# One transfer for the constants, x ahead of the weights, 34 matmuls on zeros at the start, and another sequence of units in a decoder layer on eight cores

### What is the reference?

```python
z = x @ W_in                      # conv: B, C, u; attention: q, k, v; indexer: qi, ki, wi; two gates
y_a = B * causal_depthwise_conv3(C * u)
ki = layer_norm(ki, g, b)
score = sum_h wi[h] * relu(qi[h] @ ki.T)          # causal; each query keeps its 256 best keys
y_b = softmax attention of q, k, v over the kept keys        # 8 heads of 64, 2 kv heads
mix = (sigmoid(gA) * (y_a @ P_a) + sigmoid(gB) * (y_b @ P_b)) @ W_o
h = layer_norm(alpha * x + mix)
out = layer_norm(alpha * h + relu(h @ W_up)**2 @ W_down)
```

### Which lines change?

The eight constants come in one packed transfer of SyncE. 34 matmuls on a zeroed tile, into a PSUM region that nothing reads, stand ahead of TensorE's first projection. `xl 0` stands ahead of `w_kw` in the list of units; the loads of w_qi, w_q, w_k and w_v become units of their own. The projections and gates wait for the four pieces of x one by one between their matmuls (the first, `ki`, still waits for all four). The planner has other durations for some parts, another set of leads, and a further term (`NUDGE`) for each job. The gates' weights wait for all projections rather than those of block 3, and the first two tiles of the second norm wait for ScalarE's last two of the first.

```diff
 
 RING = 6
+WARM = 34
 GROUP = 2
 
...
-    return [(kind, j, 3) for kind in ("qi", "q") for j in range(4)] + [("ki", 3), ("kit", 3), ("k", 3), ("v", 3)]
+    return [(kind, j, m) for kind in ("qi", "q") for j in range(4) for m in range(4)] + [(kind, m) for kind in ("ki", "kit", "k", "v") for m in range(4)]
 
 
...
-    units = [("const",), ("load", "w_kw"), ("xl", 0), ("load", "w_qi"), ("load", "w_q"), ("xl", 1), ("xl", 2), ("xl", 3)]
+    units = [("const",), ("warm",), ("xl", 0), ("load", "w_kw")] + [("lqi", j) for j in range(4)] + [("lq", j) for j in range(4)]
+    units += [("load", "w_k"), ("load", "w_v"), ("xl", 1), ("xl", 2), ("xl", 3)]
     units += proj_units(0) + index_units(1) + proj_units(1) + bisect_units(1)
     for p in range(2, PAIRS + 1):
         units += index_units(p)
...
-    return n / 2400 + 0.005
+    return n / 2400 + 0.0026
 
 
...
-        part("sp", 3.5, lag=6.0)
-        part("dve", 4.0)
+        part("sp", 1.6, lag=3.0, mb=0.12)
+        part("dve", 1.9)
+    elif kind == "warm":
+        part("pe", 2.0 + WARM * 0.24)
     elif kind == "xl":
-        part("pool", 2.2 if u[1] == 0 else 0.9, lag=2.0, mb=1.0)
+        part("pool", 4.5 if u[1] == 0 else 2.1, lag=3.0, mb=1.2)
     elif u == ("load", "w_kw"):
-        part("pool", 0.6, lag=2.0, mb=0.15)
-    elif u == ("load", "w_qi"):
-        part("pool", 2.2, lag=2.0, mb=1.0)
+        part("pool", 0.8, lag=2.0, mb=0.18)
+    elif kind in ("lqi", "lq") or u in (("load", "w_k"), ("load", "w_v")):
+        part("pool", 0.55, lag=2.0, mb=0.3)
     elif kind == "ki":
         m = u[1]
...
-        part("pe", 8 * mm(512), [("pool", ("xl", m)), ("pool", ("load", "w_qi" if kind == "qi" else "w_q"))] + free, take=[u])
+        weights = ("load", "w_" + kind) if kind in ("k", "v") else ("l" + kind, u[1])
+        part("pe", 8 * mm(512), [("pool", ("xl", m)), ("pool", weights)] + free, take=[u])
         after = [("pe", u)] + free
         if kind == "v":
             after.append(("dve", ("const",)))
         part("any", (0.8, 1.0) if kind == "v" else evict_us(512), after, frees=[u])
-    elif u == ("load", "w_q"):
-        part("pool", 3.2, lag=2.0, mb=1.5)
     elif kind == "dw":
         i = u[1]
...
 DMA_RATE = 0.18
 WITH_PAIR = {2: (("attention", (0,)), ("attention", (3,))), 3: (("projections", (2,)),), 4: (("attention", (2,)),), 5: (("projections", (3,)),)}
 AFTER_PAIRS = (("attention", (1,)), ("gates", ()), ("convolution", ()))
-LEAD = {"sc": 40, "ixa": 150, "rl": 150, "ixb": 150, "ga": 300, "gb": 300, "q": -600, "k": -600, "v": -600, "qi": -300, "ki": 5, "kn": 5, "kit": 5, "pp": -20, "wo": -40, "lh": 10, "ln": 10, "nb": 10, "hT": 10, "pre": -5, "gw": 40, "up": -5}
+LEAD = {'bis': 966, 'cb': -1237, 'cc': 1901, 'const': 2552, 'cu': -1051, 'cw': 4864, 'dn': 1880, 'down': 1437, 'dw': -1323, 'ga': -1120, 'gb': -1125, 'gl': 2226, 'gs': 1736, 'gw': 538, 'hT': -289, 'hr': 4210, 'ixa': 418, 'ixb': -572, 'ixe': 638, 'k': -3046, 'ki': 1640, 'kit': 4801, 'kn': 7011, 'l2': 547, 'l3': -1890, 'lh': -2925, 'ln': -539, 'load': 9, 'lq': 6, 'mask': -3253, 'mk': 2199, 'nb': 2538, 'pp': -1674, 'pre': -3901, 'pv': -1505, 'q': -3278, 'qi': -1847, 'range': 3532, 'rl': -850, 'sc': -574, 'up': 408, 'v': -1157, 'warm': 49, 'wdn': -1516, 'wo': 207, 'wup': 3321, 'xl': 5, 'xr': 254, 'ym': -3781}
 SAME_SHAPE = 0
+SWITCH_US = 0.12
+NUDGE = {('at', 0, 0): 4254, ('at', 0, 1): 3983, ('at', 0, 2): 3879, ('at', 0, 3): 1319, ('at', 1, 0): -4479, ('at', 1, 1): 6086, ('at', 1, 2): -666, ('at', 1, 3): -817, ('at', 2, 0): 8423, ('at', 2, 1): 5398, ('at', 2, 2): 4764, ('at', 2, 3): -1966, ('at', 3, 0): -2126, ('at', 3, 1): -247, ('at', 3, 2): -7639, ('at', 3, 3): 1830, ('c', 0): -6888, ('c', 1): -8946, ('c', 2): -10736, ('c', 3): -1703, ('g', 0): -1502, ('g', 1): 884, ('g', 2): -1883, ('g', 3): -2267, ('g', 4): -951, ('g', 5): 6634, ('g', 6): -3488, ('g', 7): -4410, ('ix', 1): 7324, ('ix', 2): 3182, ('ix', 3): 3839, ('ix', 4): 1683, ('ix', 5): 9330, ('ix', 6): 6398, ('ix', 7): 7461, ('kp', 0): 1654, ('kp', 1): 2245, ('kp', 2): -133, ('kp', 3): -247, ('pp', 0): -4028, ('pp', 1): -3805, ('pp', 2): -7189, ('pp', 3): 3189, ('qp', 0): -2255, ('qp', 1): 4214, ('qp', 2): 1782, ('qp', 3): -2302, ('vp', 0): -261, ('vp', 1): -4979, ('vp', 2): -3266, ('vp', 3): -1837, ('wo', 0): 8331, ('wo', 1): 1134, ('wo', 2): 635, ('wo', 3): 166}
 BANKS = {"sc": (0, 1, 2, 3), "ixl": (0, 1, 2, 3), "acc": (5, 6, 7), "sacc": (4, 5, 6)}
 URGENT = ("bis", "mask", "mk", "range", "ixe", "dn", "ym", "dw")
...
 
     return {"sc": "quarters", "ixa": "quarters", "ixb": "quarters", "pv": "columns"}.get(unit[0], "whole")
+
+
+def job_of(u):
+
+    kind = u[0]
+    if kind in ("ki", "kn", "kit", "qi", "q", "k", "v"):
+        return kind[0] + "p", u[-1]
+    if kind in ("ixa", "rl", "ixb", "dw"):
+        return "ix", u[1] if kind == "ixb" else u[1] // 2
+    if kind in ("sc", "pv"):
+        return "at", u[1], u[2]
+    if kind in ("ga", "gb", "gw"):
+        return "g", u[1]
+    if kind in ("cc", "cu", "cb", "cw"):
+        return "c", u[1]
+    if kind in ("pp", "gl"):
+        return "pp", u[2]
+    if kind in ("wo", "ln", "lh", "nb", "hT", "xr"):
+        return "wo", u[1] // 4
+    return kind, 0
 
 
...
-                rank[x.engine, u] = n - (10000 if u[0] in URGENT else LEAD.get(u[0], 0))
+                rank[x.engine, u] = n - (10000 if u[0] in URGENT else LEAD.get(u[0], 0) + NUDGE.get(job_of(u), 0))
         left, ready, followers = {}, {}, {}
         for key, x in parts.items():
...
-                    us += 0.1
+                    us += SWITCH_US
                     shape = shape_of(x.unit)
                 end = now + us
...
+    k.consts = at(0, "consts", [448], F32)
+    k.ident = k.consts[:, 0:64].bitcast(BF16)
+    k.triT = k.consts[:, 64:128].bitcast(BF16)
...
     k.ones = at(3968, "ones", [64], BF16)
+    k.blank = at(154 * KB, "blank", [512], BF16)
     k.y_bT = [at((70 + 4 * m) * KB, "y_bT%d" % m, [4, 512], BF16) for m in range(4)]
...
-    def project(group, p, w, x, n=NCH):
+    def project(group, p, w, x, n=NCH, pieces=()):
         for c in range(n):
+            if pieces and c % 2 == 0:
+                pe.wait_ge(*pieces[c // 2].at("in"))
             i = nc.tensor.matmul(p, w(c), x[:, c, :], start=(c == 0), stop=(c == n - 1))
         i.then_inc(*done.on(group))
 
     for u in units:
         kind = u[0]
-        if kind == "ki":
+        if kind == "warm":
+            pe.wait_ge(*dve.at(("blank",)))
+            for n in range(WARM):
+                nc.tensor.matmul(k.ps.psum[:, 3584:4096], k.blank[:, 0:128], k.blank, start=True, stop=True)
+        elif kind == "ki":
             m = u[1]
...
...
             else:
                 w, loaded = (k.w_qi[u[1]], k.qi_in[u[1]]) if kind == "qi" else (k.w_q[u[1]], k.q_in[u[1]])
             pe.wait_ge(*loaded.at("in"))
-            for piece in range(4):
-                pe.wait_ge(*k.x_in[m][piece].at("in"))
-            project(u, b.f32, lambda c: w[:, c, :], k.xT[m])
+            project(u, b.f32, lambda c: w[:, c, :], k.xT[m], pieces=k.x_in[m])
         elif kind == "v":
             m = u[1]
             b = bank(u)
...
             b = bank(u)
             s = ("ga", "gb").index(kind)
             pe.wait_ge(*k.gw_in[dc % 3].at(("in", dc)))
-            for piece in range(4):
-                pe.wait_ge(*k.x_in[m][piece].at("in"))
-            project(u, b.f32, lambda c: k.w_gs[dc % 3][:, s, c, :], k.xT[m])
+            project(u, b.f32, lambda c: k.w_gs[dc % 3][:, s, c, :], k.xT[m], pieces=k.x_in[m])
         elif kind == "pp":
             dc, m = u[1:]
             for s, y in enumerate((k.y_aT[m], k.y_bT[m])):
...
             v.wait_ge(*act.at(("ln", t - 2)))
         else:
             v.wait_ge(*done.at(("ob", t - 2, 1)))
+            if t < 2:
+                v.wait_ge(*act.at(("ln", NT - 2 + t)))
         nc.vector.bn_aggr(out=mv[:, 0:2], in_=st[:, 0:12]).then_inc(*done.on(("var" + name, t)))
 
     def residual(t, name, alpha, banks, loaded):
...
     for u in units:
         kind = u[0]
         if kind == "const":
+            nc.vector.memset(k.blank, 0.0).then_inc(*done.on(("blank",)))
             nc.vector.memset(k.ones, 1.0).then_inc(*done.on(("ones",)))
...
             m = u[1]
             for piece in range(4):
                 load(k.xT[m][:, 2 * piece:2 * piece + 2, :], k.x_t_d[m, piece].rearrange("p (c n) -> p c n", c=2), k.x_in[m][piece])
-        elif u == ("load", "w_qi"):
-            for j in range(4):
-                load(k.w_qi[j], k.w_qi_d[j].rearrange("p (c n) -> p c n", c=NCH), k.qi_in[j])
+        elif kind == "lqi":
+            j = u[1]
+            load(k.w_qi[j], k.w_qi_d[j].rearrange("p (c n) -> p c n", c=NCH), k.qi_in[j])
         elif kind == "ki":
             m = u[1]
             mv = k.mv[m % 2].rearrange("p (t s) -> p t s", t=4)
             p.wait_ge(*dve.at(("var", m)))
             rstd(mv[:, :, 1], mv[:, :, 3], mv[:, :, 2], LN_EPS, ("rstd", m))
-        elif u == ("load", "w_q"):
```

(37 more changed lines are left out.)

### What did one profiled run look like?

One profiled execution on the slowest core, in us unless ns is written; L12 is line 12 of the kernel. 1 busy time (PEld: TensorE's weight loads), 2 busy tenths in 40 slices (PEclk: granted clock), 3 DMA queues, 4 the chain that ended last, 5 costly groups with the idle time before them and its releaser, 6 DMA issues.

```text
span 1120.6 us, 20722 instructions; the slowest of 8 cores (1104.3 to 1120.6 us)
## 1 busy us (share of the span) xinstructions
PE 1055.5 (94%) x6773; PEld 465.0 (41%) x6773; DVE 669.0 (60%) x1203; ACT 508.0 (45%) x707; POOL 333.4 (30%) x793
## 2 busy tenths in 40 slices
PE   4899989999989699999888999999999999999997
PEld 2344434434334233344334444444444444444443
DVE  1468678897868888878648867534323422442144
ACT  1478778888968956776303344400330032003200
POOL 6276365543411540001338744201001100110011
PEclk9899999999999899999998999999999999999999
DMA  9841166764563159945697776922541254125010
GB/s 132 127 77 21 20 112 151 171 134 133 145 157 58 20 98 149 144 82 146 216 318 253 248 265 210 314 81 76 166 167 44 76 186 153 42 89 170 1 57 38
DMA packets 35480, 146.94 MB, mean 131 GB/s; under 512 B 5200, under 2 KB 5456, under 8 KB 29264
## 3 DMA queue, kind: packets, MB, share of 16 engines
q1 hardware_dynamic: 28080, 110.34, 29.3%
q0 software_dynamic: 7296, 35.28, 21.2%
HBM read 147.32 MB, written 49.28 MB: 175 GB/s over the span
## 4 chain that ended last, share of the span: by engine, by line
PE 81%; DMA 6%; issue 4%; POOL 3%; DVE 3%; ACT 2%; SPq 0%; DVEq 0%; POOLq 0%; ACTq 0%
PE psum L855 42%; PE psum L1023 20%; PE psum L961 5%; PE psum L997 4%; PE psum L945 3%; DMA sgr<-g_scr 3%; PE psum L908 3%; DMA xT<-x_t 2%; PE psum L925 2%; ACT ptile L1098 1%; DVE sgr L1395 1%; POOL tk L1504 1%; DMA w_gs<-w_g 1%; PE psum L1006 1%; DVE st L1177 1%
## 5 line engine op out<-in xcount | busy, mean ns | idle before, releaser
L855 PE MATMUL psum<-mT,wup 128*128 128x512 bf16 x1024 | 223.6, 379 | 0.4 <-ACT rt L1149 0.4
L1023 PE MATMUL psum<-w_dn,upT 128*128 128x512 bf16 x1024 | 221.7, 379 | 0.0
L1149 ACT ACTIVATE rt<-psum 128x512 bf16<-128x512 f32 x128 | 76.4, 597 | 303.3 <-PE psum L855 299.0
L1098 ACT ACTIVATE ptile<-psum 128x1024 bf16<-128x1024 f32 (+3 forms) x160 | 135.8, 895 | 61.4 <-PE psum L945 61.2
L1023 PEld LDWEIGHTS psum<-w_dn,upT 128*128 128x128 bf16 x1024 | 100.2, 98 | 120.8
L855 PEld LDWEIGHTS psum<-mT,wup 128*128 128x128 bf16 x1024 | 99.9, 98 | 119.4 <-issue 0.5
L1459 POOL TENSOR_SCALAR mv<-mv 128x1 f32<-128x1 f32 (+1 forms) x36 | 15.0, 417 | 415.8 <-DVE mv L1165 395.8
L1422 DVE TENSOR_TENSOR upT<-rt 128x512 bf16<-128x512 bf16 x128 | 58.0, 456 | 132.7 <-ACT rt L1149 131.1
L1173 DVE SCALAR_TENSOR_TENSOR xr<-xr,psum 128x512 f32<-128x512 f32 x64 | 43.6, 682 | 131.9 <-PE psum L1023 129.3
L855 PE MATMUL psum<-xT,w_gs 128*128 128x512 bf16 x512 | 120.7, 380 | 1.3 <-DMA w_gs<-w_g 1.1
L1301 DVE TENSOR_SCALAR_CACHE_REDUCE junk<-score,tk 128x512 bf16<-128x512 f32 (+6 forms) x70 | 107.8, 1540 | 17.8 <-POOL tk L1500 11.3
(11 more groups left out here) (114 smaller groups left out, 1291.4 us busy)
## 6 DMA issues: line engine op xcount, KB each, us to landing
wup<-w_up_b SPq DMA_DIRECT2D x32, 1024.0 KB, 6.1
g_scr<-sgs SPq DMA_DIRECT2D x32, 512.0 KB, 4.5
sgr<-g_scr SPq DMA_DIRECT2D x32, 512.0 KB, 6.6
w_up_b<-w_up POOLq DMA_DIRECT2D x16, 512.0 KB, 10.6
xr<-x SPq DMA_DIRECT2D x16, 512.0 KB, 5.0
h_scr<-nn SPq DMA_DIRECT2D x16, 512.0 KB, 5.5
xr<-h_scr SPq DMA_DIRECT2D x16, 512.0 KB, 4.3
out<-nn SPq DMA_DIRECT2D x32, 256.0 KB, 3.7
```

Of the source, the lines that this page charges most:

```text
L855: i = nc.tensor.matmul(p, w(c), x[:, c, :], start=(c == 0), stop=(c == n - 1))
L1023: i = nc.tensor.matmul(b.f32, k.upT[f][:, t * 128:(t + 1) * 128], k.w_dn[f // 4][:, f % 4, half * 512:(half + 1) * 512], start=(f == 0), s ...
L1098: nc.scalar.activation(out=k.ptile[:, a % RING, :, 0:n], in_=ps.both(u + (0,), n), func=AF.Exp, scale=0.125).then_inc(*done.on(("exp", m, ...
L1149: nc.scalar.activation(out=k.rt[n % 3], in_=ps.of(u).f32, func=AF.Relu).then_inc(*done.on(u))
```

### How fast was the old version?

| | us |
|---|---|
| median of 3 runs | 1119.04 |
| lowest run | 1118.42 |
| profiled execution, device time (slowest core's span) | 1120.6 |
| spans of the eight cores | 1104.3 to 1120.6 |
| TensorE busy | 1055.5 (94%) |
| VectorE busy | 669.0 (60%) |
| ScalarE busy | 508.0 (45%) |
| GpSimd busy | 333.4 (30%) |
| matmuls of the feed-forward part (two groups of 1024) | 223.6 + 221.7 |

### Faster or slower?

Change in run time: -1.4%.

The changed kernel takes 1103.7 us (median of 4 runs, lowest 1101.18), the kernel before 1118.73 us beside it (median of 4): a ratio of 0.9861 with a 95% interval of 0.9848 to 0.9875, 15 us or 1.4% faster. One run of each kernel was in the chip's slower state (1135.9 and 1216.7 us); the ratios here leave such runs out, the medians do not.

What follows compares the result with a forecast made beforehand. The prediction took TensorE to bound the kernel, busy for 1055.5 of 1120.6 us. Taking 3.5 us for the head and 15 us for the middle off 1119 us gave about 1100 us, range 1083 to 1117 us.

Steps and rivals of the forecast that it cites:

- TensorE bounds the kernel, with 65 us idle, and the feed-forward part stays as it is: Whole kernel: TensorE busy 1055.5 of 1120.6 us; the end, 445 us of feed-forward matmuls, is full and stays.
- The head gives 3 to 4 us, by zeros that raise the clock, by the transfers and by the waits for pieces: Kernel start: warm matmuls about 4 us, counted half; fewer SyncE transfers perhaps 1 us; waits by pieces about 1 us.
- The reason for counting half: Kernel start: what is done sooner then waits for x of block 1, so half the saving is counted.
- Another sequence fills about 15 of the 38 us idle in the middle: Idle 13.1 us in 360:440, 12.0 us in 520:600, some 13 us of smaller gaps; about 15 us counted as won.
- no term of the sum: The sum's terms: head 3.5 us and middle 15 us, taken off 1119 us; the end stays.
- Time saved at the start waits for x of block 1: Kernel start: x of block 1 lies behind all early projection weights on one queue, from which the diff takes no bytes.
- The way to the other side, index weights that come later and hold up the masks: Mask making slips, TensorE stalls again as long as in 360:440: 1119 + 13 = 1132 us; slower by over 2% 0.06.

### Why was the prediction right in its time and wrong in its reasons?

The kernel went from 1118.7 to 1103.7 us, and the forecast was 1100 us, in a range of 1083 to 1117 us. The main cause is the new sequence of units, that is the planner's new leads and nudges: with the new sequence and the old head (eight transfers of constants, no zeros, whole-block waits for x) the kernel took 1103.6 us, and with the old leads and no nudges, all else changed, 1125.6 us.

- **TensorE bounds the kernel, with 65 us idle, and the feed-forward part stays as it is.** Right. It is busy for 1053.7 of 1102.4 us, of which 9.3 us are zeros, and from 600 us on it hardly waits but for 7.6 us behind its last matmul, as before.
- **The head gives 3 to 4 us, by zeros that raise the clock, by the transfers and by the waits for pieces.** Wrong. All three parts of the new head, put into the old sequence, gave a ratio of 0.9997 (0.9986 to 1.0008), at most 1.6 us. The reason for counting half, that what is done sooner waits for x of block 1, was sound and did not go far enough: the second ki projection (that of block 1) started 1.8 us sooner, but TensorE waited 4.80 us for x of block 1 ahead of it instead of 4.39 us, and it ran at the lower clock again. In the changed kernel the zeros bring nothing either: 1103.0 us without them. They raise the clock, since the first 32 small matmuls took 1.20 us instead of 2.08 us; then, on the slowest core, TensorE waits 1.1 us for w_q, and the next sixteen matmuls take 5.30 us, where sixteen at full clock take 3.63 us. On five of the eight cores these sixteen ran at full clock, and still only 0.4 us was won by the second ki projection, in the mean over cores. The Trainium skill says in "TensorE: Matmul & The Clock Gate" (What's actually happening) that the throttled clock is the default and that activity releases it; the trace agrees both ways, with zeros 0.43 us apart at first and 0.22 us later, and with q matmuls 0.43 us apart again behind the two short waits.
- **Another sequence fills about 15 of the 38 us idle in the middle.** This step failed in its place, and that its size came out is luck: the new sequence with the old head brought 15 us (a ratio of 0.9873), but the idle time from 360 to 680 us was 26.1 us before and 27.8 us after. By TensorE's progress (its matmuls counted at full-clock time), the new sequence with the old head is 12.6 us ahead at the end, in the mean over cores, and 10.7 of these us are won by some 60 to 70 us into the run. Four things show there, between the slowest cores of that kernel and of the kernel before: the wait of 4.4 us for x of block 1 is gone, a wait of 0.9 us for w_qi as well, the matmuls behind that wait no longer run at the lower clock (2.7 us by their starts: 0.9 on the ki group, 0.3 and 0.5 on two index groups, 1.0 on eight of 512 columns), and between 60 and 72 us TensorE is idle for 0.3 instead of 2.1 us. That is 9.8 us, of which 7.1 us (the wait for x of block 1 and the lower clock behind it) belong to no term of the sum. The first of the four holds on every core: the wait of 2.4 to 5.4 us for x of block 1 is gone on all eight.
- **Time saved at the start waits for x of block 1.** Right as a mechanism, yet the prediction took that wait for fixed and did not ask what a new sequence could put into it. Moving six units was not enough to fill it: with two q projections and the rest of an index pair put ahead of the second ki in the old sequence the kernel took 1119.6 us against 1120.3, as TensorE then waited 2.5 to 3.1 us for index logits instead of 0.5, on all cores, and on two of them 2.5 and 3.1 us for x of block 2. The new sequence also asks for x of block 2 later (51.5 instead of 48.6 us) and puts attention scores of block 0 between; which of the two matters was not tested.
- **The way to the other side, index weights that come later and hold up the masks.** The cause came true and the effect did not: w_k and two of the four pieces of w_q were issued ahead of the first piece of w_qi, and the first index matmul started at 30.95 instead of 28.81 us, but from 360 to 440 us TensorE stood still for 6.3 us instead of 13.1 us.

What stays open: which leads or nudges matter. With the old leads and no nudges, all else changed, the start is as good (19.6 us lost against 19.0 with 40 us of work begun), and all of it is lost again in the bisection and merge stages, 131 us against 109 at the end. So the early gain is not enough: the rest of the sequence has to hold it. That it is needed is likely, not shown: no run had the new sequence's later part behind the old start. What the runs show is that time lost at the start of the new sequence is passed on: with twice as many zeros TensorE was 3.1 us behind with 40 us of work begun and 2.9 us with 250 us begun, and the kernel took 3.4 us longer (1 to 6 us by the intervals). How the nudges hold the gain wasn't tried one by one.

### What carries over to other kernels?

Before crediting a filled wait, follow what the units that fill it leave behind (here waits for index logits on every core, and on two cores the next block of x from the same queue), and compare sequences by work begun per time, since waits move from one stretch to another. A change of many parts is split best into "same order, new instructions" and "new order, old instructions": two such runs settled here what two traces left open. Matmuls on zeros paid nothing here: 34 of them ended before x had landed and saved 0.4 us by the second ki projection, and 68 of them kept the clock up but held TensorE 5.4 us longer. Read more cores than the slowest one before a wait is called the cause; here the slowest core's waits for w_qi and for x of block 2 were missing or shorter on most others.

### What did the runs show of the hardware?

- Eight small transfers of constants were issued from 1.07 to 5.93 us on SyncE's queue, and VectorE's first use of them came at 18.06 us; the one packed transfer was issued in 0.38 us and used at 3.74 us. No difference of the time comes of it: with the eight transfers put back, and neither zeros nor waits by pieces, the kernel took 1103.6 us. TensorE's first transposes, which need the constants, came at 26.8 us in the kernel before.
- On the slowest core of the changed kernel the 34 matmuls on zeros stood 0.43 us apart up to the ninth and 0.22 us from the tenth on (granted clock 1.2 and then 2.4 GHz). Behind them TensorE waited, over the eight cores, 1.3 to 2.6 us for x. On seven cores the 32 small matmuls behind that wait took 1.20 us, at full clock; on core 3, with a wait of 2.19 us, they took 2.07 us, while four cores with longer waits (2.44 to 2.60 us) kept the clock. So the length of the wait alone did not decide it.
- Cores that run the same program differ by 16 us in the kernel before (1104.3 to 1120.6) and by 9 us after, in these two profiled runs (12 us in the mean over ten other runs of the kernel before). Most of the difference before arises in the merge: from its first matmul on the branch weights to the start of its last the fast core 2 took 106.1 us and the slow core 3 116.9 us. From 520 to 640 us VectorE's longest waits (for whom: us in total, times, longest) were, on core 2 and then on core 3:

```profile
DVE sgr L1395 <- DMA sgr<-g_scr: 9.5, 5, 3.3
```

```profile
DVE sgr L1395 <- DMA sgr<-g_scr: 17.5, 4, 6.8
```

  The reloads of the gates kept the slow core's VectorE 8.0 us longer. From 500 to 650 us TensorE in turn waited 11.0 us for these moves of VectorE on core 3 and 5.2 us on core 2; the matmuls behind the longest of these waits, 4.1 us on core 3, ran at the lower clock (pairs of 0.69 us where they take 0.38 to 0.41 us). Why the same reloads take longer on some cores was not tested.
